# A two-layer decoder trunk: the values of the last 16 tokens in four column groups of TensorE

**Profile.** How to read it: one execution, slowest core, us unless ns; L and a number is a source line. 1 busy time by engine, 2 the same in 40 slices (tenths; PEclk the granted TensorE clock), 3 DMA queues, 4 the chain that set the end, 5 groups by cost and what they waited for, 6 DMA issues and landing times.

```text
span 1603.8 us, 21755 instructions
## 1 busy us (share of the span) xinstructions
PE 1546.9 (96%) x7530; PEld 1249.7 (78%) x7530; DVE 1227.1 (77%) x1297; ACT 973.1 (61%) x1228; POOL 203.6 (13%) x244
## 2 busy tenths in 40 slices
PE   7999989999999988999999999999999999999997
PEld 5646779999865655888888888888888888888885
DVE  5878448645556643988988988888888888888897
ACT  1314333433311433888888888888888888888785
POOL 4455000120034401600000000000000000001100
PEclk9998799999999978999999999999999999999999
DMA  8401148954441105999999999999999999999993
GB/s 279 145 0 54 28 143 257 310 178 144 166 150 53 53 27 196 371 394 382 381 393 369 378 391 365 388 393 359 387 393 352 395 394 354 395 392 357 349 393 130
DMA packets 210602, 442.61 MB, mean 276 GB/s; under 512 B 13602, under 2 KB 40808, under 8 KB 210552
## 3 DMA queue, kind: packets, MB, share of 16 engines
q1 hardware_dynamic: 203832, 427.45, 73.6%
q0 software_dynamic: 3200, 11.56, 2.1%
q10 hardware_dynamic: 3520, 2.95, 0.7%
HBM read 426.17 MB, written 15.76 MB: 276 GB/s over the span
## 4 chain that ended last, share of the span: by engine, by line
PE 89%; DVE 5%; ACT 2%; DMA 1%; issue 1%; POOL 1%; DVEq 0%; ACTq 0%; POOLq 0%
PE bank L402 87%; PE bank L819 1%; DMA weight_ring<-in_moe_w 1%; PE bank L565 0%; PE bank L783 0%; DVE weights_lo L1834 0%; DMA late_region<-in_x 0%; PE bank L749 0%; DVE late_region L364 0%; DVE hT L1493 0%; DVE rstd L1484 0%; DVE cosT L365 0%; ACT late_region L1141 0%; ACT weights_hi L1141 0%; DVE rstd L1480 0%
## 5 line engine op out<-in xcount | busy, mean ns | idle before, releaser
L1834 DVE TENSOR_TENSOR weights_lo<-weight_ring,weights_hi 128x2048 fp32r<-128x2048 f32 x338 | 772.3, 2290 | 126.3 <-ACT weights_hi L1141 126.2
L1141 ACT ACTIVATE weights_hi<-weight_ring 128x1024 fp32r<-128x1024 f32 x676 | 712.2, 1061 | 162.1 <-PE bank L402 150.1
L402 PE MATMUL bank<-weights_hi,expert_hT_hi 128*128 128x512 f32 x896 | 353.9, 395 | 2.7 <-DVE expert_hT_lo L1897 2.1
L402 PE MATMUL bank<-weights_hi,expert_hT_lo 128*128 128x512 f32 x896 | 349.7, 390 | 0.0
L402 PE MATMUL bank<-weights_lo,expert_hT_hi 128*128 128x512 f32 x896 | 349.1, 390 | 0.0
L402 PEld LDWEIGHTS bank<-weights_hi,expert_hT_hi 128*128 128x128 f32 x896 | 168.4, 188 | 37.0 <-issue 2.3
L402 PEld LDWEIGHTS bank<-weights_hi,expert_hT_lo 128*128 128x128 f32 x896 | 168.1, 188 | 35.9
L402 PEld LDWEIGHTS bank<-weights_lo,expert_hT_hi 128*128 128x128 f32 x896 | 168.4, 188 | 33.5
L402 PE MATMUL bank<-weights_hi,expert_gT_hi 128*128 128x512 f32 x448 | 175.1, 391 | 0.0
L402 PE MATMUL bank<-weights_hi,expert_gT_lo 128*128 128x512 f32 x448 | 174.5, 389 | 0.0
L402 PE MATMUL bank<-weights_lo,expert_gT_hi 128*128 128x512 f32 x448 | 174.4, 389 | 0.0
(11 more groups left out here) (325 smaller groups left out, 1644.8 us busy)
## 6 DMA issues: line engine op xcount, KB each, us to landing
weight_ring<-in_moe_w SPq DMA_DIRECT2D x336, 1024.0 KB, 8.0
weight_ring<-in_dense_w SPq DMA_DIRECT2D x32, 1024.0 KB, 7.2
weight_ring<-in_w_in SPq DMA_DIRECT2D x8, 2048.0 KB, 13.1
weight_ring<-in_w_out SPq DMA_DIRECT2D x4, 2048.0 KB, 7.7
h_slots<-attn_temps SPq DMA_DIRECT2D x12, 514.0 KB, 9.9
attn_temps<-h_slots POOLq DMA_DIRECT2D x7, 514.0 KB, 7.4
y_slots<-hT POOLq DMA_DIRECT2D x7, 512.0 KB, 5.6
y_slots<-attn_temps SPq DMA_DIRECT2D x5, 512.0 KB, 10.4
```

The lines of the kernel that those rows point to most:

```text
L402: return nc.tensor.matmul(o, lhsT, rhs, start=start, stop=stop)
L1141: return nc.scalar.activation(dst, src, ACT.Copy)
L1834: v.tensor_tensor(w_lo[:, m % SPLITS, :], mslot(m), w_hi[:, m % SPLITS, :].bitcast(F32), ALU.subtract).then_inc(ev("split_lo"), 1)
```

**Old kernel.**

- time, median of 3 runs: 1607.61 us (1604.76 to 1608.81)
- the profiled execution: 1605.31 us, span 1603.8 us, mean granted clock 0.976
- TensorE matmul busy: 1546.9 us (96%)
- VectorE busy: 1227.1 us (77%)
- ScalarE busy: 973.1 us (61%)
- GpSimd busy: 203.6 us (13%)
- chain that ended last: PE 89%, DVE 5%, ACT 2%, DMA 1%

**Computes.**

```python
for l in range(DEPTH):                       # DEPTH = 2
    h = _rmsnorm(res, norm_mix_g[l])         # (272, 1024)
    z = h @ w_in[l]
    u, dq, dk, dv, fq, fk, fv, fg = jnp.split(z, offs, axis=-1)
    #  256 512 512 512 256 256 256 4  columns
    ssm_out  = _s5(u, ...)
    diff_out = _diff_attention(dq, dk, dv, ...)      # 4 heads, values 128 wide
    fox_out  = _forgetting_attention(fq, fk, fv, ...) # 4 heads, values 64 wide
    mixed = jnp.concatenate([ssm_out, diff_out, fox_out], axis=-1)
    res = res + mixed @ w_out[l]
    h = _rmsnorm(res, norm_ffn_g[l])
    if l % 2 == 0:
        ffn = _swiglu(h, dense_w1[l // 2], dense_w3[l // 2], dense_w2[l // 2])
    else:
        ffn = _moe(h, moe_router[l // 2], moe_w1[l // 2], moe_w3[l // 2], moe_w2[l // 2])
    res = res + ffn
return _rmsnorm(res, final_norm_g)[:, N_META:]
```

**Change tried.** The eight products of the 16-token tile no longer accumulate in one place. Each now takes the last 32 tokens, and product k goes to rows 32r to 32r+31 of the bank, r = k mod 4, so that each of four column groups of the array sums two of them. ScalarE copies the four partial sums (128 partitions) to `vparts`, and one product with a constant 128x16 matrix of ones and zeros (`tail_pick`) sums the four parts of the last 16 tokens, in a new PSUM group that ScalarE copies to `vtok`. The sum for `fv` runs behind the `fg` projection, that for `dv` behind the first `fqk` projection. GpSimd makes the constant at the start, in three more steps.

```diff
--- before.py
+++ after.py
@@ -105,6 +105,7 @@
         t_dve, t_pool = cut(late, 7200, L), cut(late, 7472, L)
         silu_t = cut(late, 2 * DPARTS[0][1] * L, 2, L)
         g_raw = cut(region["mixedT"], 0, 2, L)
+        vparts = cut(region["mixedT"], 5 * L, 768)
         xtok = cut(late, 0, 3, D)
 
         s_buf = [cut(attn, 0, 2, L), cut(attn, 544, 2, L), cut(region["sinT"], 1088, 2, L)]
@@ -183,6 +184,7 @@
         router = cut(router_t, 0, KD, NE)
         small = sb("small", 340)
         ints = sb("ints", 20, I32)
+        tail_pick = sb("tail_pick", TAIL - 16)
 
         def sm(i, n=8):
             return small[:, i:i + n]
@@ -477,10 +479,20 @@
             def mixer_inputs(l, n):
                 steps = []
 
-                def feature(cname, key, cols, last):
-                    def f(key=key, cols=cols, last=last):
+                def sum_tail(key, at, cols):
+
+                    pe.wait_ge(ev("constants_ready"), 2)
+                    evacuated(pe, f"z{l}{key}2")
+                    b = open_group(pe, f"z{l}{key}sum")
+                    close_group(mm(b[0:TAIL - 16, 0:cols], tail_pick[:, :], vparts[:, at:at + cols], True, True),
+                                f"z{l}{key}sum")
+
+                def feature(cname, key, cols, last, tail=None):
+                    def f(key=key, cols=cols, last=last, tail=tail):
                         w = chunk_ready(pe, f"{cname}{l}")
                         ins = project(n, f"z{l}{key}", w, cols[0], cols[1], False)
+                        if tail:
+                            sum_tail(*tail)
                         if last:
                             pe.wait_ge(bank_full[groups[f"z{l}{key}"][0]], groups[f"z{l}{key}"][1] + 1)
                             pe.sem_inc(chunk_used, 1)
@@ -493,7 +505,12 @@
                         name = f"z{l}{key}{t}"
                         b = open_group(pe, name)
                         for k in range(KD):
-                            ins = mm(b[0:qn, 0:cols], hT[:, k, q0:q0 + qn], w[:, k, 0:cols], k == 0, k == KD - 1)
+                            if t == 2:
+                                r = k % 4
+                                ins = mm(b[TAIL * r:TAIL * r + TAIL, 0:cols], hT[:, k, L - TAIL:L], w[:, k, 0:cols],
+                                         k < 4, k >= 4)
+                            else:
+                                ins = mm(b[0:qn, 0:cols], hT[:, k, q0:q0 + qn], w[:, k, 0:cols], k == 0, k == KD - 1)
                         close_group(ins, name)
                         if last:
                             pe.wait_ge(bank_full[groups[name][0]], groups[name][1] + 1)
@@ -508,14 +525,14 @@
                 pe.sem_inc(chunk_used, 1)
                 for t in range(3):
                     tokens("fvg", "fv", 256, t, False)
-                feature("fvg", "fg", (256, FH), True)
+                feature("fvg", "fg", (256, FH), True, ("fv", 512, 256))
                 for cname in ("dq", "dk"):
                     for h in range(DH):
                         feature(cname, f"{cname}{h}", (P * h, P), h == DH - 1)
                 for t in range(3):
                     tokens("dv", "dv", 512, t, t == 2)
                 for i in range(4):
-                    feature("fqk", f"fqk{i}", (P * i, P), i == 3)
+                    feature("fqk", f"fqk{i}", (P * i, P), i == 3, None if i else ("dv", 0, 512))
 
                 def tile_of_states(i):
                     if i == 0:
@@ -571,10 +588,10 @@
                 kind, h, _ = UNITS[u]
                 evacuated(pe, f"at{l}_{u}")
                 if kind == "f":
-                    evacuated(pe, f"z{l}fv2")
+                    evacuated(pe, f"z{l}fvsum")
                     v, dv = vtok[:, :, 512 + FD * h:512 + FD * h + FD], FD
                 else:
-                    evacuated(pe, f"z{l}dv2")
+                    evacuated(pe, f"z{l}dvsum")
                     v, dv = vtok[:, :, DV * h:DV * h + DV], DV
                 name = f"o{l}_{u}"
                 b = open_group(pe, name)
@@ -987,6 +1004,9 @@
             step(g.affine_select(out=tri, in_=tri, compare_op=ALU.is_ge, fill=0.0, base=-1,
                                   pattern=[[1, P]], channel_multiplier=-1))
             step(g.memset(avgV, 1.0 / DV))
+            step(g.tensor_tensor(tail_pick[:, :], ident[:, 16:TAIL], ident[:, TAIL + 16:2 * TAIL], ALU.add))
+            for h in range(2, 4):
+                step(g.tensor_tensor(tail_pick[:, :], tail_pick[:, :], ident[:, TAIL * h + 16:TAIL * h + TAIL], ALU.add))
             step(g.memset(ones_row, 1.0))
             step(g.memset(b_exp_t[:, :], 0.0))
             step(g.iota(slot_iota, [[1, P]], base=0, channel_multiplier=0, allow_small_or_imprecise_dtypes=True))
@@ -1195,8 +1215,15 @@
 
                 def tokens(key, cols, t):
                     b = take(act, f"z{l}{key}{t}")
-                    qn, at = TT[t][1], 512 if key == "fv" else 0
-                    release(copy(vtok[0:qn, t, at:at + cols], b[0:qn, 0:cols]), f"z{l}{key}{t}")
+                    at = 512 if key == "fv" else 0
+                    if t == 2:
+                        release(copy(vparts[:, at:at + cols], b[:, 0:cols]), f"z{l}{key}{t}")
+                    else:
+                        release(copy(vtok[:, t, at:at + cols], b[:, 0:cols]), f"z{l}{key}{t}")
+
+                def tail_summed(key, at, cols):
+                    b = take(act, f"z{l}{key}sum")
+                    release(copy(vtok[0:TAIL - 16, 2, at:at + cols], b[0:TAIL - 16, 0:cols]), f"z{l}{key}sum")
 
                 def feature(key, dst, h):
                     b = take(act, f"z{l}{key}{h}")
@@ -1214,6 +1241,7 @@
                     b = take(act, f"z{l}fg")
                     release(nc.scalar.activation(fgz[0:FH, :], b[0:FH, 0:L], ACT.Identity, bias=fb_t[0:FH, l:l + 1]),
                             f"z{l}fg")
+                    tail_summed("fv", 512, 256)
 
                 def fox(i):
                     act.wait_ge(ev("fox_select"), 2)
@@ -1221,6 +1249,8 @@
                     dst, h = (fqa, fka)[i // 2], 2 * (i % 2)
                     copy(dst[0:64, h, :], b[0:64, 0:L])
                     release(copy(dst[0:64, h + 1, :], b[64:P, 0:L]), f"z{l}fqk{i}")
+                    if i == 0:
+                        tail_summed("dv", 0, 512)
 
                 steps = [lambda t=t: tokens("fv", 256, t) for t in range(3)] + [forget]
                 steps += [lambda h=h, k=k, d=d: feature(k, d, h) for k, d in (("dq", dqT), ("dk", dkT)) for h in range(DH)]
```

**After the run.** Run time stayed within half a per cent, down by 0.20%.

The changed kernel took 1604.57 us, the median of 9 runs (1601.3 to 1605.77); the kernel before took 1607.61 us in the same rounds (1604.76 to 1609.01). The ratio is 0.9980, 95% interval 0.9970 to 0.9989: about 3 us less, where 7 were forecast.

What follows compares the result with a forecast made beforehand. TensorE was taken to set the pace where the change acts and in the expert stage; 6.0 us from layer 1 and 2.0 from layer 0 made about 8, of which 7 were kept: 1600.6 us, range 1597.0 to 1605.5.

Steps and rivals of the forecast that it cites:

- Column groups overlap for products over all 128 rows: In the 16-token tails, four column groups overlap by about 2.8, perhaps 4: products fall to about 1.3 and 2.5 us.
- Layer 1 yields 6.0 us: In layer 1 TensorE sets the pace, so both shortened tails count, 2.0 us for 256 columns and 4.0 for 512.
- The 256-column tail of layer 0 yields 2.0 us: In layer 0 the first, 256-column tail shortens TensorE's path and counts in full, 2.0 us.
- The 512-column tail of layer 0 yields nothing, because the wait behind it is ended by GpSimd: In layer 0 TensorE already waits 0.91 us for POOL's last turned states, so the tail's 4.5 us only lengthen that wait.
- The product that sums its four parts, moved behind that wait, costs 0.9 us against 0.9 us won: In layer 0 the 512-column tail's sum, moved behind the wait for POOL, costs 0.9 us against some 0.9 us won.
- 1 us was kept back for new waits: Of about 8 us less in sum, 7 were kept, to allow for new waits on evacuations.

**Why the prediction was wrong: layer 1 gave what it should, layer 0 took half of it back.**

The main cause of the result: the change gains 6 to 7 us in layer 1 and gives about half of them back in layer 0. With the change in layer 1 alone the kernel took 1600.59 us beside 1606.65 before (ratio 0.9956, 0.9943 to 0.9969); with both layers changed the ratio is 0.9980. What gives it back is the short 512-column tail of layer 0: with that part alone undone the ratio is 0.9953 (0.9941 to 0.9966), 4.3 us faster than the full change. It lengthens a wait of TensorE for GpSimd to 5.09 us; the work behind the wait then runs at a granted clock of 0.50 in place of 1.00 and takes 2.9 us more, and the sum takes 0.95 us.

- **Column groups overlap for products over all 128 rows: right, and between its two figures.** The forecast took a factor of 2.8 from eight records of score products, and allowed for a factor of 4. The sixteen records went from 7.04 to 1.92 us (3.7 times) and from 3.63 to 1.07 us (3.4 times). The Trainium skill's page "TensorE: Matmul & The Clock Gate", section "Part 3: Packing small matmuls — row/col tiling", gives 2.38 times for three column tiles of 32 columns; this trace agrees that the gain comes near the number of tiles, and shows it for four.
- **Layer 1 yields 6.0 us: right.** TensorE is busy 19.85 of 20 us there before and 19.82 after, its two changed steps give 2.55 and 4.12 us in the two traces, 5.7 us from the dense block to the experts with the steps between them counted, and the kernel changed in that layer alone, 6 to 7 us faster, confirms that the shift passes through the expert stage.
- **The 256-column tail of layer 0 yields 2.0 us: wrong.** The forecast took TensorE as the pace of that layer too, without looking for what TensorE waits for next. But the state-space weights that come next on TensorE are made by VectorE, which ended only 0.18 us before TensorE arrived. TensorE came to their transposes at 56.93 us in place of 59.15, waited 1.19 us there, and began them 1.03 us sooner, of which 0.98 had been there before any changed product. What was left is 0.05 us. The kernel changed in layer 1 alone has a ratio of 0.9956, and with this tail changed as well 0.9953.
- **The 512-column tail of layer 0 yields nothing, because the wait behind it is ended by GpSimd: right.** The wait went from 0.91 to 5.09 us. Even with seven of its eight products left out, 6 us less work, TensorE left the wait no sooner (95.30 us after the layer's first products, 95.29 in the kernel before), and the kernel was not faster (ratio 1.0011, 1.0000 to 1.0022).
- **The product that sums its four parts, moved behind that wait, costs 0.9 us against 0.9 us won: wrong, the step with the largest error.** First, there was no 0.9 us to win: TensorE cannot leave the wait sooner by coming to it sooner. The sum is a net cost of 0.95 us. Second, the forecast took a longer wait as free. The granted clock, 1.00 from 116 to 126 us in the kernel before, fell to 0.50 at about 117.2 us (0.80 is the mean of the slice from 116 to 118), 4.4 us after TensorE fell idle, and stayed there to 124 us, 6 us into the work behind. Records of the same kind took 2.02 us in place of 1.10 and 5.41 in place of 3.94. That is 2.9 us, found by filling the wait with five useless products: the wait was 1.73 us, the clock stayed at 1.00, and from the end of the wait to the first transposes of probabilities it took 6.91 us in place of 9.83. The same page of the Trainium skill, section "HAM oscillation — how this bites in real kernels", describes this for waits for DMA: a wait between bursts of matmuls lowers the clock, and the next burst starts slow. Seven traces, of both kernels and of five variants, agree for this step, where the wait is for GpSimd: the clock fell in the three with waits of 5.09, 5.09 and 6.77 us, and in none of the four with 1.73 or less.
- **1 us was kept back for new waits: not shown either way.** No run isolates such waits.

Put together, by the traces: layer 1 gains about 6 us, the 256-column tail of layer 0 about 0, and its 512-column tail loses 3.9 (2.9 + 0.95), which leaves 2 us gained; measured were 3 us.

What stays open is how much of the 3.9 us reaches the end of the kernel. Undoing the short 512-column tail of layer 0 gained 4.3 us, but on the kernel before the same part alone cost 1.1 us by the ratio (interval -0.3 to 2.6), although the step from the end of the wait to the first transposes took 9.46 us in its trace, against 5.96 before. Filling the wait made the kernel 2.1 us faster than the full change by the ratios, but the two intervals overlap. In the traces the loss is still there at the dense block: from the end of the wait to there the three kernels with a long wait took 105.69, 106.06 and 108.88 us, and the four with a short one 101.89 to 104.13. Low stretches of the clock later in layer 0 differ from trace to trace, and in the kernel before come with no single wait over 0.80 us in the 10 us ahead, so that not every low stretch is one of a long wait. Between 150 and 190 us the mean granted clock is 0.62 in the kernel before and 0.79 in the one changed in layer 1 only, whose code up to there has the same products. From the end of the wait to that of the output projection the two need 95.78 and 93.54 us (119.16 to 214.94, and 119.34 to 212.88). That is 2.2 us that no change made, as large as what is left unexplained; the +1.10 us that the full change shows ahead of the dense block is likewise not put down to it.

**What to carry to other kernels.**

Before counting a saving on the busiest engine, look for the next thing that it waits for, or has just not waited for, and for the slack there: here a slack of 0.18 us at one place took nearly all of a 2.0 us saving, and at the other there was already a wait of 0.91 us, although TensorE was busy 35.17 of 36 us between 24 and 60 us and 26.79 of 28 between 100 and 128. A wait of several microseconds on TensorE is also not merely lost time: if the granted clock falls in it, the work behind pays. Here the better form was to leave the long version where it only fills a wait; moving useful work in was not tried. One change applied at four places is four changes; the two in layer 1 carried everything.

**What was not expected of the hardware.**

- Four column groups of 32 columns with float32 products over all 128 rows ran 3.7 times as fast as the same products in one place at 512 columns, and 3.4 times at 256.
- A single wait of 5.09 us on TensorE was followed by 6 us of work at a granted clock of 0.50, costing 2.9 us; one of 6.77 us cost only 1.5 us, since the clock had fallen at about 115.4 us, 3.5 us before the wait ended, and was back at 1.00 about 3.3 us into the work. In the same step a wait of 1.73 us was followed by a granted clock of 1.00 throughout.
- Low stretches also come without a long wait: in the kernel before, the granted clock fell to 0.50 at about 150.1 us, after ten microseconds in which TensorE was busy 8.68 us and never waited over 0.80 us. No run shows what sets them off.
